# Turning and storing the sample rows of group D in an earlier stage, and dealing the samples' recurrence over other iterations

## The diff under test

`TokenMix` now turns the six operands to rows beside the last four projection tiles (the output gate of group D): TensorE transposes two operands at each of three points, ScalarE copies them into a ring of two row buffers, and SyncE's queue stores each to DRAM. The delta rule no longer does this; its loads of the sample state and rows are issued first in the stage, ahead of the `mix_back` loads. The 16 parts of the samples' recurrence, before in segments 3, 8, 13 and 16 of iterations 1 to 4, are put into 3, 3, 3, 4 and 3 segments of iterations 0 to 4.

```diff
+        ring = k.both[0:NS, 22 * NT:22 * NT + 2 * GW]
+        self.row_at = [ring[:, GW * n:GW * n + GW] for n in range(2)]
+        self.row_order = (0, 3, 2, 1, 4, 5)
...
+        pe.wait_ge(self.bounded, 4)
+        pe.wait_ge(self.stepped, 4)
         for g in range(PAIRS + 1):
+            for m in (2 * g, 2 * g + 1):
+                if m < 6:
+                    self.turn_row(pe, m)
             yield 7
...
         for g in range(PAIRS):
             self.powers(act, g)
+            for m in (2 * g, 2 * g + 1):
+                if m < 6:
+                    act.wait_ge(self.turned, 5 + m + 1)
+                    if m >= 2:
+                        act.wait_ge(self.stored, 32 + 32 * (m // 2))
+                    act.copy(self.row_at[m % 2], bank[0:NS, m % 4, :]).then_inc(self.rowed_a, 1)
             yield
...
+    def turn_row(self, pe, m):
+        n = self.row_order[m]
+        if n == 1:
+            pe.wait_ge(self.bent, 9)
+        if n == 4:
+            pe.wait_ge(self.signed, 4)
+        if m >= 4:
+            pe.wait_ge(self.rowed_a, 2 + m - 3)
+        for i in range(4):
+            last = pe.transpose(self.bank[0:NS, m % 4, P * i:P * i + P], self.row_of[n][:, i, NP:NT], self.k.c("ident"))
+        last.then_inc(self.turned, 1)
...
+        yield 15
+        for m, n in enumerate(self.row_order):
+            sp.wait_ge(self.rowed_a, 2 + m + 1)
+            sp.dma_start(k.sample_rows[:, GW * n:GW * n + GW], self.row_at[m % 2]).then_inc(self.stored, 16)
+            if m % 2:
+                yield
...
-                if it == 0 and seg < 6:
-                    sample_rows(seg)
...
+    PARTS_AT = [(it, seg) for it, segs in enumerate(((7, 12, 17), (3, 8, 16), (3, 8, 14), (3, 8, 13, 16), (2, 5, 8))) for seg in segs]
...
-                if it == 1 and seg == 2:
+                if (it, seg) == self.PARTS_AT[0]:
                     dve.wait_ge(self.loaded, 16 * (1 + 2 * NB))
                     self.samples.choose(dve, step)
-                if 1 <= it <= DS and seg in (3, 8, 13, 16):
-                    if seg == 3:
-                        advance = self.samples.advance(dve, step, self.summed_y, it - 1)
-                    next(advance)
+                if (it, seg) in self.PARTS_AT:
+                    next(parts)
...
+        load(samples.state[:, :, :], k.state_wkv[bass.ds(l, 1)].rearrange("a s h (b i) j -> (a s h b) i j", b=2))
+        samples.load(load)
         for g in range(3):
             sp.dma_start(k.mix_back[:, 4 * g:4 * g + 4, :], mix_rows(k)[g]).then_inc(self.mix_came, 16)
-        load(samples.state[:, :, :], k.state_wkv[bass.ds(l, 1)].rearrange("a s h (b i) j -> (a s h b) i j", b=2))
-        sp.wait_ge(self.kept["rows"], 6)
+        yield
+        sp.wait_ge(self.summed_y, DS)
         rows = Loads(sp, self.saved)
-        for at, part in self.row_parts:
-            rows(k.sample_rows[:, at:at + part.shape[1]], part)
-        rows.wait()
-        samples.load(load)
-        yield
-        sp.wait_ge(self.summed_y, DS)
```

More of the change, by code:

```diff
@@ L1968, in __init__ @@
         self.lam = k.both[:, 16 * NT:16 * NT + 3072].rearrange("p (x y j t) -> p x y j t", x=2, y=3, j=4)
-        self.ft = k.ft
+        self.ft = ft = k.ft
+        self.row_of = (ft[:, R_SLOT:R_SLOT + 4], k.logw, ft[:, K_SLOT:K_SLOT + 4], ft[:, V_SLOT:V_SLOT + 4], k.kap, k.beta)
         self.order = [4, 13, 5, 6, 7, 8, 0, 1, 2, 3, 9, 10, 11, 12]
@@ L2070, in act @@
         yield
-        act.activation(k.logw[:, :, NP:NT], k.logw[:, :, NP:NT], ACT.Exp, scale=DECAY)
+        act.activation(k.logw[:, :, NP:NT], k.logw[:, :, NP:NT], ACT.Exp, scale=DECAY).then_inc(self.bent, 1)
         for g in range(PAIRS):
             self.powers(act, g)
+            for m in (2 * g, 2 * g + 1):
[4 more added lines that the diff above has]
+                    act.copy(self.row_at[m % 2], bank[0:NS, m % 4, :]).then_inc(self.rowed_a, 1)
             yield
@@ L2227, in sp @@
         sp.dma_start(k.s_shift[bass.ds(l, 1)].rearrange("a n w -> (a n) w"), self.last[1:NB + 1, :]).then_inc(self.stored, 16)
+        yield 15
[4 more added lines that the diff above has]
+                yield
         yield LAST
-        sp.wait_ge(self.stored, 32)
+        sp.wait_ge(self.stored, 32 + 16 * 6)
         meet(sp, self.left, 4)
@@ L2245 @@
 ITER, SEGS = PAIRS + 2, 20
-MADE = "rows pair low n2 m2 vrow n4 d2 m4 brow m8 d4 krow dt d q qt q2 z key t x u grown y total spread final back total_s spread_s".split()
-KEPT_AS = ("rows n rest br m d1 n2 m2 vrow n4 d2 m4 brow m8 d4 krow dt d q qt q2 z ak ar t x u state y "
+MADE = "pair low n2 m2 vrow n4 d2 m4 brow m8 d4 krow dt d q qt q2 z key t x u grown y total spread final back total_s spread_s".split()
+KEPT_AS = ("n rest br m d1 n2 m2 vrow n4 d2 m4 brow m8 d4 krow dt d q qt q2 z ak ar t x u state y "
            "final back ended centered squared logged rooted mixed stepped_o").split()
@@ L2271, in __init__ @@
         self.ends = k.ends_d
-        mix, scratch = k.mix.rearrange("p i t -> p (i t)"), k.scratch.rearrange("p i t -> p (i t)")
-        self.rows = [mix[0:NS, GW * n:GW * n + GW] for n in range(4)] + [scratch[0:NS, GW * n:GW * n + GW] for n in range(2)]
-        self.row_parts = ((0, mix[0:NS, 0:4 * GW]), (4 * GW, scratch[0:NS, 0:2 * GW]))
+        scratch = k.scratch.rearrange("p i t -> p (i t)")
         self.row = scratch[0:NS, 0:GW]
@@ L2278, in __init__ @@
         ft = k.ft
-        self.sources = (ft[:, R_SLOT:R_SLOT + 4], k.logw, ft[:, K_SLOT:K_SLOT + 4], ft[:, V_SLOT:V_SLOT + 4], k.kap, k.beta)
         self.keys, self.values, self.y = ft[:, K_SLOT:K_SLOT + 4], ft[:, V_SLOT:V_SLOT + 4], ft[:, R_SLOT:R_SLOT + 4]
@@ L2313, in pe @@
         eye = k.c("eye64")
[L2315 to L2320, removed]
         def product(g, name, n, left, right):
@@ L2505, in act @@
         k, made, kept = self.k, self.made, self.kept
-        def sample_rows(n):
-            act.wait_ge(made["rows"], n + 1)
-            act.copy(self.rows[n], self.bank[0:NS, 3, :]).then_inc(kept["rows"], 1)
         def copy(g, name, n, out=None):
@@ L2657, in finish @@
             dve.tensor_tensor(out, y, offsets, ALU.add).then_inc(kept["mixed"], 1)
+        parts = self.samples.parts(dve, step, self.summed_y)
         for it in range(ITER):
@@ L2702, in sp @@
         load, back, store = Loads(sp, self.loaded), Loads(sp, self.returned), Loads(sp, self.stored)
+        load(samples.state[:, :, :], k.state_wkv[bass.ds(l, 1)].rearrange("a s h (b i) j -> (a s h b) i j", b=2))
+        samples.load(load)
         for g in range(3):
             sp.dma_start(k.mix_back[:, 4 * g:4 * g + 4, :], mix_rows(k)[g]).then_inc(self.mix_came, 16)
-        load(samples.state[:, :, :], k.state_wkv[bass.ds(l, 1)].rearrange("a s h (b i) j -> (a s h b) i j", b=2))
-        sp.wait_ge(self.kept["rows"], 6)
-        rows = Loads(sp, self.saved)
-        for at, part in self.row_parts:
-            rows(k.sample_rows[:, at:at + part.shape[1]], part)
-        rows.wait()
-        samples.load(load)
         yield
         sp.wait_ge(self.summed_y, DS)
+        rows = Loads(sp, self.saved)
         for s in range(NB):
@@ L2748, in choose, with parts @@
         step.then(dve.tensor_tensor(self.mine[:, :, :], self.mine[:, :, :], self.other[:, :, :], ALU.add))
+    def parts(self, dve, step, summed_y):
+        for t in range(DS):
+            yield from self.advance(dve, step, summed_y, t)
     def advance(self, dve, step, summed_y, t):
@@ L2753, in advance @@
         over_j = lambda v: v.unsqueeze(2).to_broadcast([P, HALF, C])
+        if t:
+            dve.wait_ge(summed_y, t)
         step.then(dve.tensor_tensor(Z, S, over_i(4), ALU.mult))
```

## What the kernel has to compute

```python
def step(S, inp):
    rt, wt, kt, vt, kkt, at = inp
    sa = jnp.einsum('nhij,nhj->nhi', S, -kkt)
    S = (S * wt[:, :, None, :] + sa[..., None] * (kkt * at)[:, :, None, :]
         + vt[..., None] * kt[:, :, None, :])
    return S, jnp.einsum('nhij,nhj->nhi', S, rt)
...
S, y = lax.scan(step, s0.astype(F32), (tm(r), tm(decay), tm(k), tm(v), tm(kk), tm(a)))
```

## Where the time went without the edit

| | before |
|---|---|
| time, median of 3 runs | 3206.45 us (3193.91 to 3225.26) |
| profiled execution: its own time / its span | 3230.27 / 3228.5 us |
| TensorE busy | 2848.0 us (88%) |
| VectorE busy | 1504.1 us (47%) |
| ScalarE busy | 923.2 us (29%) |
| DMA, mean | 88 GB/s |

### Its profile

The page is one execution under the profiler, slowest core; times in us unless marked ns, Lnnn a source line. Parts: engine busy times, 40 slices in busy tenths (PEclk is TensorE's granted clock), DMA queues, the critical chain, the costliest instruction groups (busy, mean ns, idle before and its releaser), DMA issues. The chain is left out here.

```text
span 3228.5 us, 62650 instructions
## 1 busy us (share of the span) xinstructions
PE 2848.0 (88%) x25856; PEld 2670.0 (83%) x25856; DVE 1504.1 (47%) x2618; ACT 923.2 (29%) x1751; POOL 83.6 (3%) x132
## 2 busy tenths in 40 slices
PE   2998999999896997869979989999998959886995
PEld 2998989997784887869979989899878758785995
DVE  3432353225744485953343324421476337597333
ACT  3222243213221252232232224321332215322221
POOL 0000000000000000000001000000000000000000
PEclk7998999999998799979989999999999969997997
DMA  4322334432233222033333133354322422201432
GB/s 153 90 76 61 82 104 126 142 104 73 50 98 96 52 73 72 3 128 108 98 81 85 50 94 101 84 151 132 88 54 62 118 57 74 90 3 47 152 113 83
DMA packets 413104, 283.32 MB, mean 88 GB/s; under 512 B 44204, under 2 KB 386156, under 8 KB 408334
## 3 DMA queue, kind: packets, MB, share of 16 engines
q1 hardware_dynamic: 412238, 274.80, 30.4%
q10 hardware_dynamic: 576, 4.46, 0.3%
HBM read 243.00 MB, written 36.18 MB: 86 GB/s over the span
## 5 line engine op out<-in xcount | busy, mean ns | idle before, releaser
L360 PE MATMUL acc<-h_hi,in_w_hi 128*128 128x272 f32 x3968 | 902.6, 309 | 56.4 <-DVE h_lo L686 31.4
L360 PE MATMUL acc<-h_hi,in_w_lo 128*128 128x272 f32 x3968 | 836.1, 293 | 0.0
L360 PE MATMUL acc<-h_lo,in_w_hi 128*128 128x272 f32 x3968 | 835.9, 293 | 0.0
L360 PEld LDWEIGHTS acc<-h_hi,in_w_hi 128*128 128x128 f32 x3968 | 642.5, 194 | 120.3 <-issue 47.6
L360 PEld LDWEIGHTS acc<-h_lo,in_w_hi 128*128 128x128 f32 x3968 | 639.8, 193 | 0.0
L360 PEld LDWEIGHTS acc<-h_hi,in_w_lo 128*128 128x128 f32 x3968 | 637.0, 194 | 0.0
L387 DVE TENSOR_TENSOR in_w_lo<-in_w_raw,in_w_hi 128x512 fp32r<-128x512 f32 x496 | 348.9, 710 | 512.5 <-ACT in_w_hi L383 509.8
L383 ACT CAST in_w_hi<-in_w_raw 128x512 fp32r<-128x512 f32 x496 | 303.2, 617 | 500.5 <-PE acc L360 363.5
L360 PE MATMUL out_acc<-mix_hi,out_w_hi 128*128 128x272 f32 x1024 | 215.1, 292 | 29.9 <-DVE mix_lo L746 29.9
L360 PE MATMUL out_acc<-mix_hi,out_w_lo 128*128 128x272 f32 x1024 | 214.2, 291 | 0.0
L360 PE MATMUL out_acc<-mix_lo,out_w_hi 128*128 128x272 f32 x1024 | 213.5, 290 | 0.0
(11 more groups left out here) (395 smaller groups left out, 3479.9 us busy)
## 6 DMA issues: line engine op xcount, KB each, us to landing
in_w_raw<-in_w_in SPq DMA_DIRECT2D x488, 256.0 KB, 2.9
region<-in_cache_sb_kv SPq DMA_DIRECT2D x128, 256.0 KB, 3.1
out_w_raw<-in_w_out SPq DMA_DIRECT2D x128, 256.0 KB, 2.7
regions<-in_cache_dsa SPq DMA_DIRECT2D x64, 160.0 KB, 2.1
region<-x_spill SPq DMA_DIRECT2D x8, 1088.0 KB, 11.3
x_spill<-region SPq DMA_DIRECT2D x32, 272.0 KB, 2.1
mix_spill<-mix SPq DMA_DIRECT2D x6, 1088.0 KB, 5.4
mix_back<-mix_spill SPq DMA_DIRECT2D x6, 1088.0 KB, 7.2
```

The lines of the kernel that those rows point to most:

```text
L360: last = pe.matmul(self.acc[:, i % 2, c, 0:HALF_N], w[:, u % RING, t, :], part[:, f, HALF_N * c:HALF_N * c + HALF_N], start=first and w is ...
```

## On the chip

New time over old: 1.0066, so slower.

The change makes the kernel slower: 3225.68 us median of 11 runs (3216.69 to 3241.77), against 3206.45 us before (3191.74 to 3225.26, 11 runs). The ratio is 1.0066, 95% interval 1.0044 to 1.0088, that is about 21 us more.

A forecast was written before the change was run, and what follows sets the result against it. TensorE bounds the front, VectorE the delta rule from its second iteration. Gains of 11 to 12 us per layer less 3.3 us for turnings net 8 us, 16 for two layers: 3190 us, 80% between 3170 and 3214.

The forecast's parts named there:

- VectorE as the tight engine in iterations 1 to 3: Delta rule from its second iteration: VectorE is the limit; iterations 1 and 2 lose about 5.5 and 4 us, 3 stays.
- Iteration 0 has room on VectorE, and ends 7 us later: Delta rule's iteration 0: seven passes (16 us) and the choosing (about 1 us) move in; it ends 7 us later.
- The loads in by 1239: Row loads, issued at the delta rule's start near 1225 instead of 1242.7, should be in near 1239.
- Iteration 4 with the tail 9 us shorter: Delta rule's iteration 4: loses three passes and sheds work behind the last one, about 9 us.
- Six turnings cost a front bound by TensorE 3.3 us: Front of each layer: six turnings of 0.54 us move into TensorE-bound time, adding 3.3 us per layer.
- The strongest way to the other side: Front and iteration 0: a turning or row store stalls the weight stream, iteration 0 stretches by 16 us; about 3225 us.

## Afterwards

### Why the prediction was wrong

It forecast 3190 us (3170 to 3214), about 8 us less per layer; the kernel takes 3225.68 us, and the stretches that the change touches (the last 52 to 58 us of the front, iterations 0 to 4 of the delta rule, and its tail behind the last sample pass) hold 11.2 and 12.2 us more in the two layers. The main cause is the new dealing of the samples' passes. With the old dealing put back alone, and all else as in the change, the extra length of both layers falls from 23.4 to 3.7 us and the ratio to before from 1.0066 to 1.0023. The second cause is the ring of two row buffers: with six, and all else as in the change, the extra length falls to 15.3 us and the ratio to 1.0040.

Of the 20 us per layer between forecast and measurement, iterations 1 to 3 make 9.4 and 10.3 us, iteration 0 4.1 and 4.6, iteration 4 with the tail 4.0 and 4.1, the front 2.0 and 1.6.

- **VectorE as the tight engine in iterations 1 to 3: the step that failed.** The prediction read it from VectorE being busy 22.81 of 25 us, against 21.49 for TensorE, in a stretch that holds the end of iteration 1 and the start of iteration 2, and so let these two iterations shorten by 5.5 and 4 us when passes leave them. In iteration 2 being busy was not being the limit. TensorE was busy there too, 32.21 of 35.40 us, and waited only 1.3 us for VectorE. With practically all sample passes left out of the kernel before, iteration 2 took 35.5 us in place of 35.4 (37.0 in layer 2): the passes stood in time that VectorE would have spent waiting for TensorE, and cost nothing. In iteration 1 TensorE did wait for VectorE, 7.2 us, but leaving out all passes gave back 5.5 us, no more than the prediction had put on two passes and the choosing. With the change, iteration 1 lost 3.8 and 2.4 us, and iteration 2 grew by 2.7 and 1.4. In layer 1 TensorE now waits 1.1 us there for a copy behind a part of three passes, where two passes stood before. In layer 2 it does not, and both layers show a granted clock of 0.95 to 0.96 in place of 1.00, which iteration 2 also had once with the old dealing, at 37.1 us; what the growth is due to stays open.
- **Iteration 0 has room on VectorE, and ends 7 us later: mis-sized.** It ended 11.1 and 11.6 us later, although six turnings (transposes of the samples' operands, 0.54 us each) had left it; against the run with the old dealing (30.2 and 31.4 us) it is 14 us. So little more than 2 of the 16 us were hidden. The prediction saw that adds would come behind the passes, but it did not price what TensorE does after a long wait: in layer 1 it idled 7.70 us, its granted clock fell to 0.50, and 32 products of one shape took 1.98 in place of 1.13 us. The same parts moved to later segments brought iteration 0 to 35.2 and 34.1 us, but iteration 1 to 40.0.
- **The loads in by 1239: right, but late for their place.** The rows were there 14.8 us after the stage's start (1227.89 - 1213.09), about as forecast (14 us). VectorE had come to the choosing 2.98 us before (3.57 us in layer 2) and stood waiting, which the sum did not have.
- **Iteration 4 with the tail 9 us shorter: right in kind, too large.** Iteration 4 took 15.2 us in place of 24.9, but the tail 18.6 in place of 13.9: the prompt's last chunk and norm, which had gone on under the samples' passes, now follow the last one. Net, 5 us per layer.
- **Six turnings cost a front bound by TensorE 3.3 us: wrong in kind.** The front's end grew by 5.3 and 4.9 us, but through ScalarE's waits for a place in the ring (3.26 and 3.45 us in layer 1), with weight casts behind them. With six buffers it took 52.5 us, as before, turnings included.
- **The strongest way to the other side** had been named as a row store that stalls the weight stream together with an iteration 0 stretched by all 16 us, 3225 us. Both happened, the second to about 14 us, and the prediction gave it too little weight. That the time is so close is partly luck: what iterations 1 to 3 failed to give back, the largest item above, was not in it.

The move of the rows without the ring's wait and with the old dealing gave 3199.11 us, ratio 0.9973 (0.9944 to 1.0001). So by the differences of the ratios, times 3206 us, the move is worth about -9 us, the ring +8 us (0.26%, with the new dealing) to +16 us (0.50%, with the old), and the dealing +14 us (0.43%, with two buffers) to +21 us (0.67%, with six). Each ratio is known to 0.2 or 0.3%, 6 to 10 us, so the order of the two costs is clearer in the traces, 19.7 and 25.4 us for the dealing against 8.1 and 13.8 us for the ring.

### What to carry to other kernels

An engine that is busy 90% of a stretch may still be waiting its turn there: look at how long the other engines wait for it, and empty its optional work in an experiment to see whether the stretch shortens, before you pay to move that work. When work is moved into an engine's idle gaps, compare each piece with the single gap that it goes into, since one piece of 7.8 us (the choosing and three passes) ahead of an add of 0.69 us stopped TensorE for 7.70 us here. Ahead of a wait on a small ring, look at what else stands behind it in the same engine's program, here the weight casts.

### What the runs showed of the hardware

Waits of TensorE of 7.70 us (the change), 3.71 us (its parts of iteration 0 moved to later segments) and 3.12 us (the passes of iteration 0 emptied), all in iteration 0, were each followed by products at the lower clock. With the passes emptied, behind a wait of just 3.12 us, TensorE was at it for most of the next 19.6 us, in which it was busy 15.71 us (3.03 + 12.68):

```profile
1245.00:1248.10 3.10, 0.00 (x0) 0.02 (x1) 2.13 (x7) 0.58 (x1) 0.00 (x0) 0.96 1.00 413
1248.10:1252.00 3.90, 3.03 (x52) 2.85 (x54) 1.05 (x3) 0.00 (x0) 0.00 (x0) 0.50 1.00 422
1252.00:1267.70 15.70, 12.68 (x218) 12.07 (x216) 3.59 (x7) 1.75 (x3) 0.00 (x0) 0.59 0.03 10
```

So a wait can cost more in its aftermath than in itself: that iteration 0 took 38.9 us, and 31.9 us in layer 2 of the same run, at a granted clock of 0.88. The clock does not always fall within the wait. With the parts moved later, a wait of 3.08 us ended at 1260.82; the clock was still at 1.00 a moment later and then at 0.50, with TensorE busy throughout:

```profile
1261.30:1261.80 0.50, 0.50 (x23) 0.50 (x18) 0.50 (x2) 0.00 (x0) 0.00 (x0) 1.00 0.00 0
...
1263.00:1264.00 1.00, 1.00 (x25) 1.00 (x24) 1.00 (x1) 0.00 (x0) 0.00 (x0) 0.50 0.00 0
```

In the change itself the clock was back at 1.00 from 1245.0 to 1247.5 and at 0.50 again from 1249 to 1251, although no wait of TensorE in between was longer than 0.95 us. So the wait just ahead does not by itself tell the clock of the products behind it.
